# The delta-rule scan of a hybrid backbone: two directions in one burst, or each direction in a burst of its own

**Profiler page.** How to read it: one execution, slowest core, us unless ns; L and a number is a source line. 1 busy time by engine, 2 the same in 40 slices (tenths; PEclk the granted TensorE clock), 3 DMA queues, 4 the chain that set the end, 5 groups by cost and what they waited for, 6 DMA issues and landing times.

```text
span 1957.1 us, 31591 instructions
## 1 busy us (share of the span) xinstructions
PE 1734.9 (89%) x13068; PEld 1175.9 (60%) x13068; DVE 898.4 (46%) x1653; ACT 739.0 (38%) x1558; POOL 327.8 (17%) x325
## 2 busy tenths in 40 slices
PE   2996999889899998899997899998999879988898
PEld 1663444334455554477565665468887768888686
DVE  1577555301122235533465553146667355765532
ACT  2452444440122222422353455145556344454421
POOL 0000567670000000000000344000000043221000
PEclk8997899989899999999998899999999999998899
DMA  8102000002200026244302000312222331224032
GB/s 331 48 3 89 1 1 1 1 36 91 72 1 1 1 90 209 81 151 151 112 22 78 1 1 1 122 59 69 81 92 85 132 99 57 87 72 133 4 124 94
DMA packets 68604, 140.98 MB, mean 72 GB/s; under 512 B 6165, under 2 KB 32089, under 8 KB 68334
## 3 DMA queue, kind: packets, MB, share of 16 engines
q1 hardware_dynamic: 47342, 80.05, 12.0%
q0 software_dynamic: 8640, 33.75, 5.0%
q10 hardware_dynamic: 12480, 25.17, 3.6%
HBM read 107.71 MB, written 31.17 MB: 71 GB/s over the span
## 4 chain that ended last, share of the span: by engine, by line
PE 70%; DVE 8%; ACT 6%; issue 6%; DMA 3%; POOL 2%; DVEq 1%; POOLq 1%; ACTq 1%; PEld 1%; SPq 0%; PEldq 0%
PE ps L1082 7%; PE ps L558 7%; PE ps L1505 3%; PE ps L1144 3%; PE ps L569 3%; PE ps L1531 3%; PE ps L1337 3%; PE ps L1339 3%; PE ps L1338 3%; PE ps L942 3%; PE ps L904 3%; PE ps L927 2%; DVE work L973 2%; POOL work L878 2%; PE ps L928 2%
## 5 line engine op out<-in xcount | busy, mean ns | idle before, releaser
L878 POOL TENSOR_TENSOR work<-gg,work 128x512 f32<-128x512 f32 (+3 forms) x208 | 227.2, 1112 | 209.9 <-ACT gg L1041 170.2
L973 DVE TENSOR_REDUCE work<-ps 128x1 f32<-128x512 f32 (+2 forms) x272 | 145.1, 562 | 121.2 <-PE ps L904 119.3
L1041 ACT ACTIVATE gg<-ps 128x512 f32<-128x512 f32 (+3 forms) x256 | 128.6, 517 | 145.8 <-PE ps L928 86.5
L1082 PE MATMUL ps<-hT,wring 128*128 128x512 f32 (+1 forms) x384 | 132.6, 506 | 4.3 <-DVEq L186 4.3
L558 PE MATMUL ps<-wring,hT 128*128 128x512 f32 x288 | 131.2, 610 | 3.3 <-ACT hT L431 3.3
L904 PE MATMUL ps<-kA,qA 128*128 128x128 f32 (+3 forms) x336 | 114.7, 379 | 17.0 <-DVE window_r L961 5.8
L1337 PE MATMUL ps<-hT_r,f_yh 128*128 128x512 f32 x288 | 117.3, 407 | 6.2 <-DVE wring_r L1402 6.2
L942 PE MATMUL ps<-gg,work 128*64 128x512 f32 (+3 forms) x512 | 120.1, 549 | 0.9 <-ACT gg L1041 0.9
L927 PE MATMUL ps<-qA,kA 128*128 128x512 f32 (+3 forms) x256 | 108.6, 424 | 13.1 <-ACT gg L1041 9.9
L1339 PE MATMUL ps<-hT_r,f_yl 128*128 128x512 f32 x288 | 115.3, 400 | 0.0
L1082 PEld LDWEIGHTS ps<-hT,wring 128*128 128x128 f32 x384 | 65.0, 197 | 71.9 <-issue 65.0
(11 more groups left out here) (410 smaller groups left out, 3670.6 us busy)
## 6 DMA issues: line engine op xcount, KB each, us to landing
work<-in_w_mod ACTq DMA_DIRECT2D x10, 2048.0 KB, 13.0
work<-in_x_sample SPq DMA_DIRECT2D x16, 512.0 KB, 6.7
wring<-in_w_in_even POOLq DMA_DIRECT2D x4, 2048.0 KB, 9.4
out_y_sample<-work SPq DMA_DIRECT2D x16, 512.0 KB, 3.1
work<-out_y_sample SPq DMA_DIRECT2D x16, 512.0 KB, 4.9
wring<-in_w_in_odd POOLq DMA_DIRECT2D x3, 2048.0 KB, 9.1
wring<-in_w_in_odd POOLq DMA_DIRECT2D x12, 512.0 KB, 6.9
yA_gated<-work SPq DMA_DIRECT2D x8, 576.0 KB, 2.8
```

Of the source, the lines that this page charges most:

```text
L878: mm = pool.tensor_tensor(to, pT[2 * (i % 2) + j][:, 0:(qb - qa) * P], to, ALU.add)
L973: v.tensor_reduce(dst, src, AX.X, ALU.max).then_inc(sm("mx_used"), 1)
L1041: act.activation(pT[2 * (i % 2) + j][:, 0:n], ps[:, ST_BANKS[j], 0:n], ACT.Exp, scale=0.125).then_inc(sm("p_done"), 1)
L1082: mm = pe.matmul(ps[:, n % 2, 0:m], w[:, k, b * P:(b + 1) * P], hT[:, k, o:o + m], start=(k == 0), stop=(k == KD - 1))
```

**Old kernel.**

- Measured time: 1958.54 us, median of 3 (1958.21 to 1967.2)
- Profiled execution: 1959.11 us, its span 1957.1 us
- Mean granted TensorE clock: 0.949
- TensorE busy: 1734.9 us, 89% of the span
- VectorE busy: 898.4 us, 46%
- ScalarE busy: 739.0 us, 38%
- GpSimd busy: 327.8 us, 17%
- First scan product (L2675): at 1618.2 us
- Last scan step's products (L2675): begin at 1833.4 us

**Computes.**

```python
t_mat = jnp.where(strict, jnp.einsum('bnhid,bnhjd->bnhij', kb, kc) * decay, 0.0)
sol = lax.linalg.triangular_solve(jnp.eye(CHUNK) + t_mat, rhs, left_side=True, lower=True)
u, w = sol[..., :dv], sol[..., dv:]
...
def step(s, inp):
    u_n, w_n, att_n, qd_n, kd_n, gl_n = inp
    v_new = u_n - einsum('bhcd,bhdv->bhcv', w_n, s)
    o_n = einsum('bhcd,bhdv->bhcv', qd_n, s) + einsum('bhij,bhjv->bhiv', att_n, v_new)
    s = s * jnp.exp(gl_n) + einsum('bhcd,bhcv->bhdv', kd_n, v_new)
    return s, o_n
...
o_f, s_f = delta_chunked(qd, kd, vd, g_f, beta_f, s0_f)
o_b, s_b = delta_chunked(flip(qd), ...)
y_d = rms_norm(o_f + flip(o_b), onorm) * jax.nn.silu(d_g)
```

**Modification.** A scan step is yielded once per direction. Within a slot the order was: both "sa", group 0, group 1, both "sb", group 2. It becomes: "sa" of direction 0, group 0, "sb" of direction 1 of the step before, group 1, "sb" of direction 0, group 2, "sa" of direction 1. The loops over the two directions in the engines' programs become a loop over the one given. The schedule has one slot more, in which the last "sb" of direction 1 stands, and the norms of the last head's parts come one slot later.

```diff
-            for slot in range(PER * 4 + LATER[-1] + NST + 3):
+            for slot in range(PER * 4 + LATER[-1] + NST + 4):
...
-                if hs >= 0 and n < NST:
+                scanning = hs >= 0 and n < NST
+                if scanning:
                     yield "sa", hs, n, 0
                 for g in range(NG):
                     for h in range(4):
                         yield from group_steps(h, g, slot - PER * h - LATER[g])
-                    if g == 1 and hs >= 0 and n < NST:
+                    if g == 0 and hs >= 0 and 1 <= n <= NST:
+                        yield "sb", hs, n - 1, 1
+                    if g == 1 and scanning:
                         yield "sb", hs, n, 0
+                if scanning:
+                    yield "sa", hs, n, 1
                 if 0 <= hs < 3 and NST <= n < NST + 3:
                     yield f"n{n - NST}", hs, 0, 0
-                if hs == 3 and n in (6, 7, 8):
-                    yield f"n{n - 6}", 3, 1, 0
-                if hs == 3 and n >= NST:
-                    yield f"n{n - NST}", 3, 2, 0
+                if hs == 3 and n in (7, 8, 9):
+                    yield f"n{n - 7}", 3, 1, 0
+                if hs == 3 and n > NST:
+                    yield f"n{n - NST - 1}", 3, 2, 0
...
-                    for i in range(2):
+                    for i in (k,):
                         t, a, _ = step_of(i, n)
```

More of the change, by code:

```diff
@@ L2664, in odd_pe @@
                     n, N = g, NST * h + g
-                    if n == 0:
+                    if n == k == 0:
                         pe.wait_ge(sm("d_S_in"), 32 * (h + 1))
@@ L2792, in odd_dve @@
                     n, N = g, NST * h + g
-                    if n == 0 and h >= 2:
+                    if n == k == 0 and h >= 2:
                         v.wait_ge(sm("yA_stored"), 128 + 16 * (h - 1))
-                    if n == NS and h:
+                    if n == NS and h and k == 0:
                         v.wait_ge(sm("S_stored"), 64 + 32 * h)
-                    for i in range(2):
+                    for i in (k,):
                         t, a, b = step_of(i, n)
@@ L2807, in odd_dve @@
                         else:
-                            if n == NS:
+                            if n in (NS // 2, NS):
                                 v.drain()
```

**Effect.** Run time went up by 0.54%.

The kernel takes 1968.46 us after the change (median; 1957.95 us before, in the same series), ratio 1.0054, 95% interval 1.0042 to 1.0065: 10.5 us slower, by the interval 8.2 to 12.7 us. The profiled execution after took 1965.41 us, with a span of 1963.6 us. One of the sixteen executions after fell into a slow state (2544.05 us at a granted clock of 0.643) and is left out of the ratio.

A forecast was written before the change was run, and what follows sets the result against it. The prediction took TensorE to bound the stretch where the change acts. Its terms, 10.8 - 2.5 - 1.3, made about 7 us slower: 1965.5 us, range 1961.5 to 1969.5.

The forecast's parts named there:

- What bounds it: In the stretch where scan and system steps run side by side, TensorE sets the time, busy 41.54 of 43 us.
- The pairs: Three heads whose scan runs beside systems: ten more pairs of shape changes each, 0.36 us a pair, 10.8 us slower.
- Room at the edges: Last half burst moving into a slot with room, and pairs absorbed at the edges, three heads: 2.5 us off.
- The last head: Scan running alone: directions half a step apart fill each other's copies, 2.5 instead of 2.69 us a step, 1.3 us off.
- The rival that the prediction named: The 0.16 and 0.20 us are waits that spreading bursts removes; only the tail's gain stands, 1957 us; no separate chance given.

**Why the time moved as it did, and where the prediction held.**

**The main cause, shown.** The kernel got 10.5 us slower mainly because TensorE, which before was busy without a break while a head's scan ran beside the systems of the next head, goes back and forth between 64x64 system products and 128x128 scan products ten more times per head. A burst is a run of scan products with no system step inside it. A system step behind a burst takes 0.51 us instead of 0.35, and a burst's first product pair 0.42 instead of 0.22 us, so 0.36 us for one more pair of changes. Take a head's scan stretch, from its first product to its ninth step: the change took 38.33 us, and with the same lag between the directions but two bursts per slot instead of three it took 35.65 us. TensorE's busy time fell from 38.00 to 35.60 us, for seven bursts fewer 0.34 us each; the other 0.3 us is waiting that the change has and that kernel lacks. With nothing but TensorE's order different, three bursts against two, TensorE was busy 37.92 us instead of 35.60. The whole kernel with two bursts was level with the kernel before (ratio 1.0007, 0.9992 to 1.0022, up to 4.3 us, which just leaves room for its two extra bursts per head and for the longer end of the last head told below). The Trainium skill says of this, in "TensorEngine Tiling (Array Packing)", section Key Properties, that changing the tiling mode, not just the tile, drains the engine. The surcharges in the traces fit that, 0.36 us for a pair of changes here; that they are a drain no trace shows.

**It is the shape and not the break.** In one slot of each head a system step of 128x128 products stands between scan halves. In the chain of waits of the kernel before there is no surcharge on either side:
```profile
1686.24 0.22 PE ps L2688 x2
1686.46 0.22 PE ps L2614 x2
...
1687.58 0.22 PE ps L2615 x2
1687.80 0.22 PE ps L2675 x2
```
L2688 and L2675 are scan products, L2614 and L2615 that system step: 0.22 us on both borders.

**What bounds it: right.** TensorE was said to set the time in the scan stretches; it was busy 35.80 of 35.80 us before and 38.00 of 38.30 after, at a granted clock of 1.00. The 1.46 us of idle that the prediction allowed waits to give back lay at the ends of its window and not inside the scan.

**The pairs: right, 10.8 us for thirty.** The prediction counted ten more pairs per head, 0.36 us each, in three heads. A head's scan stretch holds seven of them and one more first product (2.52 + 0.20 us), and half a step of 0.45 us moves out of it: 2.27 us, where its busy time grew by 2.20. The other 0.30 us of the 2.50 is waiting, which the prediction had at nothing.

**Room at the edges: little, if any.** The prediction took 2.5 us off, for half a burst that moves into a slot with room and for pairs absorbed outside the scan. Into the gap between a scan's ninth step and the next head's scan came the other three pairs and the half step, less that first product: 1.3 us. The first two gaps grew by 0.83 and 1.36 us, with the same mean granted clock over the two in both traces (0.91); in the two other kernels that have the change's order on TensorE there (VectorE's order put back; the old order for the last head alone) they were 0.56 to 1.62 us longer than before. So about 0.2 us per head was absorbed and not 0.8. This is rough: all rests on one trace of the kernel before, and its first gap has a pause of 2.40 us where that of after has one of 0.77.

**The last head: the step that failed.** The prediction held that, in the scan that runs alone, half a step between the directions would let one's products fill the other's copy: 2.5 us a round (one scan step of both directions) instead of 2.69, 1.3 us off in all. Measured: 2.69 us a round as before, and the stretch to the last stage 31.12 us instead of 28.98, so 2.1 us on. Without system steps between them, the four bursts of the new order (first half 0, second half 1 of the step before, second half 0, first half 1) close up: the first half of direction 1 is followed at once by the next one of direction 0, then come both second halves. It is the old round with direction 1 one step late, and that step is paid at the end. The norms that the change puts a slot later cost nothing there: from the last scan product to the last stage's first it is 5.64 us before and 5.62 after. With the old order put back for the last head alone, the stretch was 29.13 us and the kernel took 1966.9 us. The term was wrong by 3.4 us and in its sign; the forecast as a whole was 7 us, the measured loss 10.5.

**The sum.** The forecast of 1965.5 us, range 1961.5 to 1969.5, stands against 1968.46; the direction and the reason were right, and the shift of 0.54% lies just beyond the half per cent that it held most likely. That the forecast came within 3 us is partly luck: the edge term was some 2 us too large and the last head's term out by 3.4, both towards too fast a kernel. With the edge term at nothing and the last head's term mended the sum is 10.8 + 2.1 = 12.9 us, just over the upper edge of the measured 8.2 to 12.7; the middle of the measurement is 2.4 us lower. The same is missing in other kernels: with two bursts per slot the prices give 4.3 us and the ratio 1.4, with the old order for the last head 10.8 and 8.6, though both intervals still hold the sums. Where it comes back isn't settled. The third gap would be a place for it, 28.43 us before and 24.09 to 27.13 in the five changed kernels; but that is one trace of each, with granted clocks from 0.76 to 1.00, and the start of the first scan scatters by 2.45 us between the same traces.

**The rivals.** The lag alone costs nothing in the first three heads: with it and two bursts per slot a scan took 35.65 us, where the prices without any wait make 35.58. VectorE's new queue order isn't the cause: with its old order put back, and all else as changed, a scan took 38.79 us instead of 38.33. The rival that the prediction named, that the 0.16 and 0.20 us are waits which spreading removes, falls as well: TensorE's busy time grew with the bursts, from 35.60 to 37.92 us, with all other engines' order the same.

**What to carry to other kernels.**

Where TensorE is the limit and alternates between products on parts of the array and on all of it, count the changes of shape per round before moving work about: spreading small bursts evenly looks smoother and adds two surcharges for each (0.36 us here). Group by shape as far as the waits allow, and split a burst only where TensorE is seen waiting. An order made for a slot with work between its pieces must also be read where that work is missing: there the pieces close up, and a lag between two chains shrinks to a longer end.

**What the runs showed that was not expected.**

- With three bursts per slot but no lag between the directions, the kernel lost more than with the lag (13.5 us by the ratio, 40.46 us a scan): in the scan's first slot the second direction's output stands behind 2.75 us of system set-up on VectorE, and TensorE waits 1.52 us for it, 1.85 us per scan in all. With the lag that work has half a slot more and the wait nearly goes: TensorE was busy 38.00 of 38.30 us.
- TensorE pauses under "issue" in all six traces. Each head's scan starts behind a pause of about 1.05 us. In the first gap between two scans a pause stands in the middle of the same system step every time, but its length changes from trace to trace (2.40 us before the change, 0.77 after, 0.47 to 2.67 in the others). In the third gap there are 3.01 us before the change and none after, and one scan of the two-burst kernel has 1.04 us that its other two lack. The longest is nearly as large as what one head lost, so a difference of two spans says little here, and the traces were compared stretch by stretch over all heads.
